# Two products stages of a decoder step joined in one block, with the convolution's sample taps, the key search and the memory products rewritten

### What is the reference?

```python
z = rmsnorm(x, g_mix) @ w_in     # GLU | q, k, v | indexer q, k, weights | memory query | gates
# A: u = ga * sigmoid(gb); causal depthwise convolution, 31 taps, 512 channels
c = lax.conv_general_dilated(u_ext, w_dw[:, None, :], ...)
c = silu(layernorm(c + b_dw, g_ln, b_ln)) @ w_out
# B: per query the top k = 256 keys of the indexer's scores; attention over the gathered K and V
_, idx = lax.top_k(jnp.where(causal, scores, NEG), n_sel)
# C: cross-attention into 256 memory tokens
mk, mv = jnp.split(rmsnorm(mem, g) @ w, 2, axis=-1)
m = gates[:, :, 0] * oc + gates[:, :, 1] * oa + gates[:, :, 2] * om
x = x + m @ w_out
x = x + (silu(a) * b) @ w_ffn_out
```

### Which lines change?

- The stages become one block. Each is now a function that returns its five engine lists (`Parts`), and `stage_products` runs first and second behind one another on every engine. New waits stand where the block's end stood: PE waits bank by bank for ACT's evacuations before its first unit, and for the new key score's copy before its second; before the mean it waits for the row copies; SP waits for the last scores, spills and row stores; POOL for the last scores.
- ACT copies the new keys' scores out of the bank (`s_new`); DVE adds the mask later, in place.
- The prompt's search is written out, 31 times; the bit is an immediate in place of a shifted tile.
- `conv_taps` now has only the prompt rows, all four chunks, and all of it stands in the first list: one wait for each tap instead of one for each tap and chunk.
- `sample_taps` does the sample rows: for each of the 8 positions of a sequence a product of 128x992 (4 chunks, 8 sequences, 31 taps) and a sum over the taps; then the bias, four additions.
- The memory transposes go in two pairs between the units, ACT evacuates them with the gain in place; the memory products follow directly behind the last unit, ahead of the list's transposes, with five slabs instead of four; ACT does all their evacuations. The mirrored sum stands among the last transposes.
- SP loads the memory queries behind the last slab, and no longer waits for the two stores. The next stage waits for them before it first overwrites their source (`m.mkv_stored`).

```diff
 def conv_taps(nc, m, dve, tap, chunks, k0=0, k1=CW):
     for k in range(k0, k1):
         for i, c in enumerate(chunks):
-            if k > k0:
-                dve.wait_ge(tap, 2 * ((k - 1 - k0) * len(chunks) + i + 1))
-            for dst, src in ((m.cT[:, c, 0:SEQ], m.u[:, c, k:k + SEQ]),
-                             (m.cT[:, c, SEQ:NT].rearrange("p (s t) -> p s t", s=NSEQ), m.us[:, c, :, k:k + TDEC])):
...
+            if k > k0 and i == 0:
+                dve.wait_ge(tap, (k - k0) * len(chunks))
+            dst, src = m.cT[:, c, 0:SEQ], m.u[:, c, k:k + SEQ]
...
+def sample_taps(nc, m, dve, products, windowed, summed):
+    window = products.rearrange("p (c s k) -> p c s k", c=KC, s=NSEQ)
+    taps = m.wdw[:, :, :].unsqueeze(2).to_broadcast([P, KC, NSEQ, CW])
+    dst = m.cT[:, :, SEQ:NT].rearrange("p c (s t) -> p c s t", s=NSEQ)
+    for t in range(TDEC):
+        if t:
+            dve.wait_ge(summed, t)
+        nc.vector.tensor_tensor(window, m.us[:, :, :, t:t + CW], taps, ALU.mult).then_inc(windowed, 1)
+        dve.wait_ge(windowed, t + 1)
+        nc.vector.tensor_reduce(dst[:, :, :, t], window, AX, ALU.add).then_inc(summed, 1)
...
-                with dve.Fori(0, BITS) as i:
-                    nc.vector.tensor_tensor(cand[:, :], bound[:, :], bit[:, :], ALU.bitwise_or).then_inc(s_loop, 1)
...
+            for i in range(BITS):
+                link(nc.vector.tensor_scalar(cand[:, :], bound[:, :], 1 << (BITS - 1 - i), None, ALU.bitwise_or))
+                link(counts(cand[:, :].bitcast(F32), ALU.is_ge))
+                link(nc.vector.scalar_tensor_tensor(out=keep[:, :], in0=cnt[:, :], scalar=float(TOPK),
+                                                    in1=negative[:, :], op0=ALU.is_ge, op1=ALU.not_equal))
+                link(nc.vector.copy_predicated(bound[:, :], keep[:, :], cand[:, :]))
...
-                conv_taps(nc, m, dve, early_tap, range(2))
-                conv_taps(nc, m, dve, half_tap, (2,), 0, HALF_TAPS)
-                dve.wait_ge(s_ws, NSTEP + 1)
-                nc.vector.tensor_tensor(score[64:128, HALF:SW], m.B[5][64:128, 0:NS], m.newmask[64:128, :], ALU.add
+            conv_taps(nc, m, dve, early_tap, range(KC))
+            dve.wait_ge(s_new, 1)
+            nc.vector.tensor_tensor(score[64:128, HALF:SW], score[64:128, HALF:SW], m.newmask[64:128, :], ALU.add
...
+def stage_products(nc, m, gemm, first, second):
+    with nc.Block() as block:
...
+        @block.tensor
+        def _(pe):
+            gemm.slot_banks = 0
+            first.tensor(pe)
+            gemm.slot_banks = 3
+            second.tensor(pe)
...
+        def sync(sp):
+            sp.wait_ge(m.score_dots, NSTEPS + 1)
+            sp.wait_ge(m.score_sums, NSTEPS + 1)
+            for s in range(2):
+                sp.wait_ge(m.first_spilled[s], 16 * (1 + NG1 // 2) + 16)
+            sp.wait_ge(m.rows_stored, 16 * (QB + 2))
...
+            for c in range(KD):
+                if c in (1, 2):
+                    sp.wait_ge(gemm.lo_done, 2 * gemm.first[-1] + c)
+                elif c in (3, 4):
+                    sp.wait_ge(gate_out[c - 3], 16 * (NR + 1))
+                elif c > 4:
+                    sp.wait_ge(kv_full, c - NSLAB + 1)
+                sp.dma_start(slabs[c % NSLAB], wcols(m.w_mem_kv, c * P, P)).then_inc(kv_w_in[c % NSLAB], 16)
+            sp.wait_ge(s_coded, 1)
+            sp.dma_start(m.omT[:, :, :], m.queries_spill[:, 0:MH, :]).then_inc(q_back, 16)
+            sp.wait_ge(s_listed, 1)
+            sp.dma_start(m.qT[:, :, :], m.queries_spill[:, MH:, :]).then_inc(q_back, 16)
+            sp.wait_ge(kv_t_ev, 4)
+            sp.dma_start(m.o_mk.rearrange("(t p) n -> p t n", p=P), mkv[:, :, 0:512]).then_inc(m.mkv_stored, 16)
+            sp.dma_start(m.o_mv.rearrange("(t p) n -> p t n", p=P), mkv[:, :, 512:1024]).then_inc(m.mkv_stored, 16)
...
+        def tensor(pe):
...
+            for n in range(3):
+                gemm.banks_free(pe, 2 * R0, n)
+                gemm.tensor_part(pe, 4, 0, 0, n)
+            pe.wait_ge(m.new_score, 1)
+            pe.wait_ge(m.score_halves[0], NC2)
+            gemm.tensor_unit(pe, 4, 0, 1)
+            with rounds(pe, 1, RN) as r:
+                for s in range(2):
+                    gemm.tensor_unit(pe, 4, r, s)
+            pe.wait_ge(m.rows_copied, QB + 3)
+            pe.wait_ge(s_sample, TDEC + KC)
...
+            memory_turned(0)
+            gemm.tensor_segment(pe, 5)
+            memory_turned(2)
+            gemm.tensor_segment(pe, 6)
...
-                conv_taps(nc, m, dve, half_tap, (2,), HALF_TAPS, CW)
-                conv_taps(nc, m, dve, late_tap, (3,))
+            dve.wait_ge(m.rows_turned, QB + 3)
+            sample_taps(nc, m, dve, m.smask[:, 0:2 * KC * NSEQ * CW].bitcast(F32), s_window, s_sample)
...
+                    if s == 1:
+                        dve.wait_ge(m.mkv_stored, 32)
```

More of the change, by code:

```diff
@@ L73 @@
 NC2 = NPAGE // (2 * PPC)
+NSTEPS = 2 * NPAIR * NC2
 class Memory:
@@ L1854, in _, with gpsimd, tensor, memory_turned @@
+        def gpsimd(pool):
+            pool.wait_ge(m.score_dots, NSTEPS + 1)
+            nc.gpsimd.iota(within[:, :], [[1, PAGE]], base=0, channel_multiplier=0,
+                           allow_small_or_imprecise_dtypes=True).then_inc(s_within, 1)
+            for u in range(2 * R0 + 2, NU):
+                gemm.lower(pool, u)
+        def tensor(pe):
+            def memory_turned(n0):
                 pe.wait_ge(mem_done, 2)
-                for n in range(4):
+                for n in (n0, n0 + 1):
@@ new lines, in tensor @@
+            for c in range(KC):
+                for n, (a, w) in enumerate(SPANS):
+                    mm = nc.tensor.matmul(m.B[3 + n][:, 0:w], m.ones[:, :], acc[:, c, a:a + w],
+                                          start=(c == 0), stop=(c == KC - 1))
+            mm.then_inc(s_mean, 1)
+            for n in range(2):
+                gemm.tensor_part(pe, 4, RN, 0, n)
+            norm.pe(pe)
+            gemm.tensor_part(pe, 4, RN, 0, 2)
+            pe.wait_ge(norm.chain, 3)
+            gemm.tensor_unit(pe, 4, RN, 1)
@@ new lines, in tensor @@
+            with rounds(pe, RN + 1, NG2) as r:
+                for s in range(2):
+                    gemm.tensor_unit(pe, 4, r, s)
+            memory_turned(0)
+            gemm.tensor_segment(pe, 5)
+            memory_turned(2)
+            gemm.tensor_segment(pe, 6)
+            pe.wait_ge(mem_ev, 4)
+            for c in range(KD):
+                pe.wait_ge(kv_w_in[c % NSLAB], 16 * (c // NSLAB + 1))
+                if c >= 2:
+                    pe.wait_ge(kv_ev, c - 1)
+                for k in range(KD):
+                    mm = nc.tensor.matmul(m.B[6 + c % 2][:, 0:NMEM].rearrange("p (t n) -> p t n", t=2),
+                                          slabs[c % NSLAB][:, k, :], memT[:, k, :, :],
+                                          start=(k == 0), stop=(k == KD - 1))
+                mm.then_inc(kv_full, 1)
@@ L2099, in _ @@
[L2099 to L2102 removed]
+                        cp = nc.scalar.activation(memx[:, n // 2, c * P:(c + 1) * P],
+                                                  m.B[6 + n % 2][:, k * P:(k + 1) * P], ACT.Identity,
+                                                  scale=m.g_mem_sb[:, c:c + 1])
@@ new lines, in scalar @@
+                    cp.then_inc(mem_ev, 1)
+                for r in range(2):
+                    for s in range(2):
+                        evac(r, s, F[i])
+                        if r == 0:
+                            gemm.round_hi(act, g[i], 1, F[i], s)
+                        elif i == 1:
+                            gemm.round_hi(act, g[2], 0, F[2], s)
+            for c in range(KD):
+                act.wait_ge(kv_full, c + 1)
+                nc.scalar.copy(mkvT[:, c, :], m.B[6 + c % 2][:, 0:NMEM]).then_inc(kv_ev, 1)
```

1309 lines of the change are left out of this document (625 added, 684 removed).

### What does the profiler show before the change?

The page is one execution under the profiler, slowest core; times in us unless marked ns, Lnnn a source line. Parts: engine busy times, 40 slices in busy tenths (PEclk is TensorE's granted clock), DMA queues, the critical chain, the costliest instruction groups (busy, mean ns, idle before and its releaser), DMA issues. The chain is left out here.

```text
span 2476.7 us, 37131 instructions
## 1 busy us (share of the span) xinstructions
PE 2217.1 (90%) x14090; PEld 2032.2 (82%) x14090; DVE 1367.6 (55%) x2222; ACT 595.3 (24%) x1065; POOL 809.9 (33%) x591
## 2 busy tenths in 40 slices
PE   5969999997899966666778799899999999999997
PEld 5929888787899955555455699898999999999997
DVE  5078999999889993965686445333211211121123
ACT  4162222231142200321333312222211211111112
POOL 5103432311211212575765324342322322322321
PEclk9989999998999977875899899999999999999999
DMA  5003222332232225687874444311111111111112
GB/s 187 18 22 78 60 61 73 98 115 85 78 107 87 90 95 205 200 284 236 267 229 142 146 136 134 127 56 34 43 43 51 42 41 53 43 38 47 43 34 97
DMA packets 231678, 249.10 MB, mean 101 GB/s; under 512 B 37283, under 2 KB 192976, under 8 KB 228989
## 3 DMA queue, kind: packets, MB, share of 16 engines
q1 hardware_dynamic: 184974, 129.15, 17.4%
q0 software_dynamic: 23552, 70.28, 9.2%
q10 hardware_dynamic: 23031, 48.07, 5.3%
HBM read 212.37 MB, written 35.43 MB: 100 GB/s over the span
## 5 line engine op out<-in xcount | busy, mean ns | idle before, releaser
L412 POOL TENSOR_TENSOR ffn_w_lo<-ffn_w_raw,ffn_w_hi 128x1024 fp32r<-128x1024 f32 (+2 forms) x108 | 219.6, 2034 | 532.0 <-ACT ffn_w_hi L203 532.0
L390 PE MATMUL banks<-h_hi,in_w_hi 128*128 128x384 f32 (+1 forms) x1056 | 350.2, 332 | 20.3 <-PEq L1237 13.1
L392 PE MATMUL banks<-h_hi,in_w_lo 128*128 128x384 f32 (+1 forms) x1056 | 346.3, 328 | 0.0
L391 PE MATMUL banks<-h_lo,in_w_hi 128*128 128x384 f32 (+1 forms) x1056 | 346.0, 328 | 0.0
L390 PE MATMUL banks<-ffn_in_hi,ffn_w_hi 128*128 128x384 f32 (+1 forms) x1032 | 338.4, 328 | 5.3 <-POOL ffn_w_lo L412 3.8
L391 PE MATMUL banks<-ffn_in_lo,ffn_w_hi 128*128 128x384 f32 (+1 forms) x1032 | 338.1, 328 | 0.0
L392 PE MATMUL banks<-ffn_in_hi,ffn_w_lo 128*128 128x384 f32 (+1 forms) x1032 | 338.1, 328 | 0.0
L390 PE MATMUL banks<-halves,ffn_w_hi 128*128 128x384 f32 (+1 forms) x846 | 277.9, 328 | 18.6 <-DVE halves L2385 11.2
L392 PE MATMUL banks<-halves,ffn_w_lo 128*128 128x384 f32 (+1 forms) x846 | 277.7, 328 | 0.0
L391 PE MATMUL banks<-halves,ffn_w_hi 128*128 128x384 f32 (+1 forms) x846 | 277.4, 328 | 0.0
L412 POOL TENSOR_TENSOR in_w_lo<-in_w_raw,in_w_hi 128x1024 fp32r<-128x1024 f32 x48 | 130.5, 2721 | 400.7 <-ACT in_w_hi L203 400.6
(11 more groups left out here) (367 smaller groups left out, 4005.2 us busy)
## 6 DMA issues: line engine op xcount, KB each, us to landing
in_w_raw<-in_w_in SPq DMA_DIRECT2D x48, 512.0 KB, 3.8
ffn_w_raw<-in_w_ffn_in SPq DMA_DIRECT2D x44, 512.0 KB, 3.7
merge_gate<-gate_spill_dram SPq DMA_DIRECT2D x24, 544.0 KB
ffn_w_raw<-in_w_ffn_out SPq DMA_DIRECT2D x24, 384.0 KB, 3.4
gate_spill_dram<-second_out ACTq DMA_DIRECT2D x16, 544.0 KB, 2.7
room<-q_spill_dram ACTq DMA_DIRECT2D x8, 1024.0 KB, 6.9
q_spread<-q_spill_dram ACTq DMA_DIRECT2D x8, 1024.0 KB, 6.8
gate_spill_dram<-first_out ACTq DMA_DIRECT2D x8, 544.0 KB, 2.8
```

The costliest lines, as they stand in the source:

```text
L390: nc.tensor.matmul(out, self.w_hi[:, s, k, :], g.hi[:, k, a:a + w], start=(k == 0), stop=False)
L391: nc.tensor.matmul(out, self.w_hi[:, s, k, :], g.lo[:, k, a:a + w], start=False, stop=False)
L392: mm = nc.tensor.matmul(out, self.w_lo[:, s, k, :], g.hi[:, k, a:a + w], start=False, stop=(k == g.kc - 1))
L412: self.m.nc.gpsimd.tensor_tensor(self.w_lo[:, s, 0:g.kc, :], self.raw[:, s, 0:g.kc, :], self.w_hi[:, s, 0:g.kc, :], ALU.subtract).then_inc ...
```

### How fast was the old version?

| | |
|---|---|
| median of three runs | 2473.02 us |
| the three runs | 2473.02, 2476.86, 2471.99 us |
| span of the profiled execution | 2476.7 us |
| mean granted clock of PE | 0.939 |
| busy of the span: PE, DVE, ACT, POOL | 90%, 55%, 24%, 33% |
| first products stage | about 185 to 586 us |
| second products stage | about 588 to 968 us |

### What did the forecast say?

PE was taken as the bound outside three waits for DVE. Seam 15.5, mean 9.7 and tail 31.7 us sum to 56.9 us, taking the 2473.0 us median to 2416 us; forecast range 2409 to 2422 us, with chance 0.74.

### What happened to the run time?

Change in run time: -2.3%.

On one chip the kernel before took 2474.9 us (median of 4 runs, 2471.99 to 2479.78) and the changed one 2418.8 us (median of 4, 2417.3 to 2419.67). The ratio is 0.9769, with a 95% interval of 0.9755 to 0.9782. Applied to the 2473.0 us from which the forecast was made it gives 2415.9; the forecast was 2416.

What follows compares the result with a forecast made beforehand.

Steps and rivals of the forecast that it cites:

- The seam: Between the two products stages: PE's 13.1 us idle and 2.4 us of slow restart go in one block, gaining 15.5 us.
- all three are waits for DVE: PE's waits between products stages (13.1 us), before the mean (8.1) and before later memory transposes (22.9) are all for DVE.
- The mean: PE's ones-products of the convolution's mean: 7.1 us less waiting and 2.6 us from a faster clock, together 9.7 us.
- The tie at the mean: Before the convolution's mean, DVE's sample taps end at 645 and PE arrives at 646.3; 1 us of waiting allowed.
- 14 excesses: In DVE's taps: short instructions' 31 us excess, 2.2 us for each of 14 POOL subtractions; 12 cost the prompt's taps 26.
- rival 1: At the convolution's mean: DVE ends 8 to 12 us behind PE, with a slow restart, about 2427 us; chance 0.13.
- The tail: From the mean on, to the next stage: memory products no longer wait for DVE's list; 69.3 us become 37.6, gaining 31.7.
- The list's cover: At the end of the second stage: DVE's list ends at 898.0, 7 us ahead of the memory products' end.
- 2: Rival at the stage's end: DVE's list is late; 12 us more on DVE would give 2421 us; chance 0.04.
- 3: Rival between the products stages: the idle time stays because a new PE or SP wait is late, 2431 us; chance 0.03.
- 4: Rival in the prompt's written-out search: instructions come late on DVE, 2493 us at 2.5 us a round; chance 0.02.
- 5: Rival at the end: overlap of DVE's list and memory products fails, up to 22.9 us return, 2439 us; chance 0.03.

### Why was the prediction right, and where not?

- **The seam, 15.5 us: the size was right, the engine was not.** The unit starts without a gap, at a clock of 1.00, and PE comes to the mean 15.6 us earlier behind the search's start (443.1 instead of 458.6). The first unit behind the seam had taken 602.36 - 588.05 = 14.3 us instead of 11.9, just the 2.4 of slow restart. The experiment that puts a wait alone back costs 15.1 us with a wait 0.7 us shorter. But the prediction says that DVE holds the block open until 585.9 and that the end costs 2 us more. POOL's drain held it, to 587.4; with DVE done at 568.1 the wait of PE was the same. So of "all three are waits for DVE" two are. The number came out by luck in this: one block has no end there, whoever it had waited for. For the search alone the same reading gave 10 us and more, and the chip gave nothing.
- **The mean, 9.7 us.** From the search's first candidate to the mean's first product D's part fell from 466.7 (669.9 - 203.2) to 443.7 us (648.0 - 204.3): 23.0. That is 15.5 of the seam and 7.5 of the wait (8.1 to 0.6); I had 7.1. Its products took 9.7 and now 7.1 us from first start to last start, 2.6 as predicted.
- **The tie at the mean: the term that was mis-sized.** In the prediction's time (the trace runs 1.1 us late from the search on) DVE should have been done at 645 and was at 635. The term is the search: 23.0 us instead of 13.9. The round was right, 0.42 us shorter instead of 0.45. What I left out are its stretched instructions. Over the median round they cost 21.0 us before and 10.5 after; I carried 14 excesses through the taps and none through the search. The other terms held: the prompt's taps took 172.7 us (439.8 to 612.5; predicted 173.1), a window product 1.19 and its sum 1.19, 2.45 us a pair (2.44), all sample taps 23.3 us with two subtractions (24.0). Since PE is the later one, the 10 us changed nothing in the time; they only made rival 1 less likely than its 0.13. The loop put back shows what a late DVE costs there.
- **The tail, 31.7 us.** D's part from the mean's last product on fell by 58.7 - 25.6 = 33.1. Put back one at a time, the list's wait is worth 25.8 and the stores' 3.2, together 29.0; the other 4.1 no run takes apart. The list's cover was said to be 7 us and was 5.7 (899.8 to 905.5). The end of the stage came 0.9 us sooner behind the products than I had it (912.4 - 905.5 = 6.9 against 913.0 - 905.2 = 7.8).
- **The sum** was 56.9, the two stages gained 58.7, the medians 56.2 and the spans 58.6. The 1.8 us of D by which it is off are 0.4 of the mean's wait and 1.4 of the tail.
- **The rivals.** 1: not here, but real, and 13.4 us of D when brought about. 2: the list kept 5.7 us. 3: no wait at the seam, its price confirmed. The cover was thinner than said, though: the first load of weights behind the page-table loads, of 512 KB, landed 6.2 us after its issue (585.7 to 591.9) and not 3.8. 4: the written-out instructions came without delay; the round is 5.94 us as said. 5: the overlap holds, and its loss measures 25.8 rather than the 22.9 that I gave it; 2.1 us of it are a slow restart of PE there too.
- **What the forecast never tested** is that its terms were worked out as if independent. They are not. The same written-out search is worth 2.0 us of D and nothing of the time in the kernel before, 13.4 us of D in the merged block with the new taps, and 22.4 (730.9 - 708.5) with the old ones. The forecast came out since all parts were made together; the same working, applied to a part alone, missed by 12 us.

### What carries over to other kernels?

Work saved on an engine is worth what stands between it and the next wait of the bounding engine, and a block's end in between is a wait too: ask first which engine is the last to reach it, its drain included (the bracket of the engines that wait doesn't tell), and whether what follows may move up. Two edits that pay out of one cover don't add up, and an edit can cost where it stands alone (some 20 us here, by estimate, for taps gathered ahead of a block's end) and be free beside another. Where totals scatter by 5 us, a distance between two instructions that enclose the edit repeats within 0.1 us and tells 3.

### What did the runs show of the hardware?

At the end of the first products stage POOL's drain took 10.1 to 10.9 us in four kernels and ended 7.9 us behind POOL's last subtraction each time, whatever DVE did; the drains of DVE took 0.02 us. This drain set the length of the seam in three of them. The end of the second stage has no such drain: POOL's ended there 0.1 us behind its last subtraction.

An instruction of DVE over 6 elements a partition, 0.17 us by itself, lasted 5.76 us, through four instructions of POOL in a row. DVE's row, and POOL's, in order of time, in the kernel before:

```profile
251.18 0.53 POOL L1215 DMA_DIRECT2D ik_page<-in_cache_idx_k  x1 [0.61 <-issue]
251.31 5.76 DVE L1625 TENSOR_SCALAR sel_bit<-sel_bit 128x6 int32<-128x6 int32 x1
...
251.72 2.41 POOL L1286 TENSOR_TENSOR room<-first_out 128x1024 f32<-128x1024 f32 x1
254.09 0.32 POOL L1287 TENSOR_TENSOR smask<-first_out 128x64 f32<-128x64 f32 x1
254.37 0.31 POOL L1288 TENSOR_TENSOR room<-first_out 128x64 f32<-128x64 f32 x1
254.65 2.39 POOL L412 TENSOR_TENSOR in_w_lo<-in_w_raw,in_w_hi 128x1024 fp32r<-128x1024 f32 x1
```

It had begun 0.4 us before the first of the four, while POOL issued a DMA (L1215); the other shift that was held, 2.85 us at 344.91, began in the same way. L1625 ended 0.03 us behind the last of the four (257.07 against 257.04), and every stretched instruction of the search in both kernels ended within 0.05 us of such an end. I had thought of one subtraction as the most that one instruction can lose, 2.2 us. The 186 counts of the search (L1605) were not stretched in the same time: 163.7 us busy in all, and the same in the changed kernel.

The Trainium skill (SBUF — State Buffer, Who interferes with whom) has an instruction with one SBUF input outside DVE's two-port modes free of POOL, and the accumulating form of tensor_scalar too; the counts agree. L1625 has a single input and was held. The same section counts the tensor_scalar without the accumulator among the instructions that can enter those modes; whether L1625 ran in one no row here shows. Its other rule, that a sum doesn't contend where a product with two inputs does, this trace bears out, by DVE and POOL in the changed kernel:

```profile
613.89 2.39 POOL L419 TENSOR_TENSOR in_w_lo<-in_w_raw,in_w_hi 128x1024 fp32r<-128x1024 f32 x1 [8.61 <-ACT in_w_hi L203]
613.99 1.19 DVE L1139 TENSOR_REDUCE room<-smask 128x32 f32<-128x992 f32 x1
...
624.72 1.19 DVE L1139 TENSOR_REDUCE room<-smask 128x32 f32<-128x992 f32 x1
625.75 2.40 POOL L419 TENSOR_TENSOR in_w_lo<-in_w_raw,in_w_hi 128x1024 fp32r<-128x1024 f32 x1 [9.46 <-ACT in_w_hi L203]
625.94 3.25 DVE L1137 TENSOR_TENSOR smask<-room,w_dw 128x992 f32<-128x992 f32 x1
```

The sum of 613.99 lies wholly under the subtraction and takes its 1.19 us; the product of 625.94 takes 3.25. The product behind the sum of 613.99, half of the subtraction being over by then, took 2.13: it lost 0.9 us instead of 2.1, where the prediction had put the rule's gain at up to 2 us.
